# Hybrid decoder layer: rows transposed by DMAs issued on ScalarE in place of TensorE transposes

## What was changed

The steps `t0` and `t1` are gone, with their PSUM banks. ScalarE casts a tile as before, waits for its own cast and for the transposing DMA of the tile before (`m_tr`), and issues a DMA that reads HB and writes the transposed tile into HT0 or HT1. TensorE's projections and gate halves wait for `m_tr` of the block's fourth tile. `c1` of tiles 2 and 3 comes some steps earlier in `end_steps`; the other casts keep their places. The transposes of the 16 meta rows stay on TensorE.

```diff
--- before.py
+++ after.py
@@ -94,12 +94,12 @@
     nxt = b + 1 < nblk
     d = [[dn[n]] if dn else [] for n in range(22)]
     n0 = lambda kind, j: [(kind, b + 1, j)] if nxt else []
-    s = [("c1", b, 0), ("c1", b, 1)] + d[0] + [("ot", b, 3)] + d[1] + d[2] + [("op", b, 3), ("n1", b, 3)]
-    s += d[3] + [("t1", b, 0)] + d[4] + [("m1", b, 3), ("c1", b, 2)] + d[5] + [("t1", b, 1)] + n0("ln", 0) + d[6] + d[7]
-    s += [("c1", b, 3), ("t1", b, 2)] + n0("m0", 0) + d[8] + d[9] + n0("c0", 0) + [("t1", b, 3)] + d[10] + n0("ln", 1)
-    s += d[11] + n0("t0", 0) + d[12] + n0("m0", 1) + d[13] + n0("c0", 1) + n0("ln", 2) + d[14] + n0("t0", 1)
-    s += d[15] + n0("m0", 2) + n0("ln", 3) + d[16] + n0("c0", 2) + d[17] + n0("m0", 3) + d[18] + n0("t0", 2)
-    s += d[19] + n0("c0", 3) + d[20] + d[21] + n0("t0", 3)
+    s = [("c1", b, 0), ("c1", b, 1)] + d[0] + [("ot", b, 3)] + d[1] + d[2] + [("op", b, 3), ("n1", b, 3), ("c1", b, 2)]
+    s += d[3] + d[4] + [("m1", b, 3)] + n0("ln", 0) + d[5] + [("c1", b, 3)] + d[6] + d[7]
+    s += n0("m0", 0) + d[8] + d[9] + n0("c0", 0) + d[10] + n0("ln", 1)
+    s += d[11] + d[12] + n0("m0", 1) + d[13] + n0("c0", 1) + n0("ln", 2) + d[14]
+    s += d[15] + n0("m0", 2) + n0("ln", 3) + d[16] + n0("c0", 2) + d[17] + n0("m0", 3) + d[18]
+    s += d[19] + n0("c0", 3) + d[20] + d[21]
     return s
 
 
@@ -107,8 +107,7 @@
 
     casts = [("cf", 0, i) for i in range(NFC + NWD)]
     order = [("set", 0, 0), ("ml", 0, 0), ("lo", 0, 0), ("ln", 0, 0), ("m0", 0, 0), ("ln", 0, 1), ("m0", 0, 1), ("c0", 0, 0),
-             ("t0", 0, 0), ("ln", 0, 2), ("m0", 0, 2), ("c0", 0, 1), ("t0", 0, 1), ("ln", 0, 3), ("m0", 0, 3), ("c0", 0, 2),
-             ("t0", 0, 2), ("c0", 0, 3), ("t0", 0, 3)]
+             ("ln", 0, 2), ("m0", 0, 2), ("c0", 0, 1), ("ln", 0, 3), ("m0", 0, 3), ("c0", 0, 2), ("c0", 0, 3)]
     steps = [step for step, _ in front_steps(0)]
     steps += [("xl", 1, j) for j in range(4)] if nblk > 1 else []
     for j in range(4):
@@ -178,7 +177,7 @@
          "gp": lambda i: ("gu", i),
          "dn": lambda i: ("wd", i // 2)}
 NBANK = {"lo": 1, "k": 2, "vs": 1, "gl": 1, "lg": 1, "cu": 1, "q": 1, "qg": 1, "kg": 1, "vg": 2, "rg": 2, "kt": 1, "am": 1,
-         "o": 2, "ot": 1, "op": 2, "t0": 1, "t1": 1, "sc": 3, "pv": 1}
+         "o": 2, "ot": 1, "op": 2, "sc": 3, "pv": 1}
 NBANK_META = {"k": 1, "vs": 1, "gl": 1, "lg": 1, "cu": 1, "kg": 2, "vg": 1, "rg": 1}
 
 
@@ -257,8 +256,6 @@
     banks = bank_plan(order)
     lnn = numbered(order, ("ml", "ln", "n1", "n2"))
     htn = numbered(order, ("c0", "c1"))
-    for step, n in numbered(order, ("t0", "t1")).items():
-        assert htn[("c" + step[0][1],) + step[1:]] == n
     wslot = lambda step: wnum[(step[1],) + CHUNK[step[0]](step[2])]
     tok = lambda b, j: 4 * (b % 3) + j
 
@@ -331,19 +328,20 @@
             sem(n) for n in ("m_ln0", "m_lnc", "m_c16", "m_c32", "m_wg2", "m_aug", "m_btok", "m_wgl", "m_wout", "m_wof"))
         m_x = [sem(f"m_x{i}") for i in range(12)]
         m_out = [sem(f"m_out{i}") for i in range(12)]
+        m_tr = sem("m_tr")
         m_ws = [sem(f"m_ws{i}") for i in range(NS)]
         m_cast = [sem(f"m_cast{i}") for i in range(6)]
         m_wc = [sem(f"m_wc{i}") for i in range(NWI)]
         m_wb = [sem(f"m_wb{i}") for i in range(NWI)]
         m_meta = sem("m_meta")
...
@@ -527,7 +525,7 @@
                 tc = slice(i * 128, (i + 1) * 128)
                 bk = banks[step]
                 if kind in ("k", "vs", "q", "qg", "kg", "vg", "rg", "gl"):
-                    on.wait_ge(a_ht, htn[("c0", b, 3)] + 1)
+                    on.wait_ge(m_tr, 16 * (htn[("c0", b, 3)] + 1))
                 if kind == "lo":
                     on.wait_ge(m_c16, 16)
                     on.wait_ge(a_meta, 1)
@@ -536,15 +534,6 @@
                         ins = pe.transpose(out=PH[bk[0]][:, kk * 16:(kk + 1) * 16], in_=HB[1][0:16, kk * 128:(kk + 1) * 128],
                                            identity=IDB[0:16, 0:16])
                     ins.then_inc(p_meta, 1)
-                elif kind in ("t0", "t1"):
-                    n = htn[("c" + kind[1], b, i)]
-                    on.wait_ge(m_c16, 16)
-                    on.wait_ge(a_hb, n + 1)
-                    bank(bk[0], a_ht, n + 1)
-                    for kk in range(8):
-                        ins = pe.transpose(out=PH[bk[0]][:, kk * 128:(kk + 1) * 128], in_=HB[n % 2][:, kk * 128:(kk + 1) * 128],
-                                           identity=IDB)
-                    ins.then_inc(p_ht, 1)
                 elif kind == "k":
                     W = weights(step)
                     for k in range(2):
@@ -742,7 +731,7 @@
                 elif kind == "gg":
                     n = b * NFC + i
                     W = weights(step)
-                    on.wait_ge(a_ht, htn[("c1", b, 3)] + 1)
+                    on.wait_ge(m_tr, 16 * (htn[("c1", b, 3)] + 1))
                     o = bank(4 + 2 * (i % 2), d_sg, n + 1)
                     mm_group(o[:, :], [(W[:, kk * 128:(kk + 1) * 128], HT1[:, kk, :]) for kk in range(8)]).then_inc(p_gu, 1)
                 elif kind == "gp":
@@ -783,15 +772,19 @@
                 elif kind in ("c0", "c1"):
                     n = htn[step]
                     on.wait_ge(d_lo, lnn[("ln" if kind == "c0" else "n1", b, i)] + 1)
-                    on.wait_ge(p_ht, n - 1)
+                    dst = HT0 if kind == "c0" else HT1
+                    on.wait_ge(m_tr, 16 * (n - 1))
                     on.wait_ge(p_meta, 1)
                     act.activation(out=HB[n % 2][:], in_=TOK[tok(b, i)][:], func=AF.Copy).then_inc(a_hb, 1)
-                elif kind in ("t0", "t1"):
-                    n = htn[("c" + kind[1], b, i)]
-                    dst = HT0 if kind == "t0" else HT1
-                    on.wait_ge(p_ht, n + 1)
-                    act.activation(out=dst[:, :, i * 128:(i + 1) * 128], in_=PH[bk[0]].rearrange("p (k t) -> p k t", k=8),
-                                   func=AF.Copy).then_inc(a_ht, 1)
+                    on.wait_ge(a_hb, n + 1)
+                    on.wait_ge(m_tr, 16 * n)
+                    if kind == "c0":
+                        on.wait_ge(p_rg, 4 * b)
+                    else:
+                        on.wait_ge(p_gu, 44 * b)
+                        if b == 0 and i == 0:
+                            on.wait_ge(p_meta, 11)
+                    act.dma_start_transpose(out=dst[:, :, i * 128:(i + 1) * 128], in_=HB[n % 2][:]).then_inc(m_tr, 16)
                 elif kind == "k":
                     on.wait_ge(p_k, 2 * b + 1)
                     if b > 0:
```

More of the change, by code:

```diff
@@ L338, in build @@
         m_meta = sem("m_meta")
-        (p_meta, p_ht, p_k, p_vs, p_gl, p_lg, p_cu, p_q, p_qg, p_kg, p_vg, p_rg, p_kt, p_a, p_o, p_u, p_ot, p_op,
+        (p_meta, p_k, p_vs, p_gl, p_lg, p_cu, p_q, p_qg, p_kg, p_vg, p_rg, p_kt, p_a, p_o, p_u, p_ot, p_op,
          p_sc, p_pv, p_gu, p_dn) = (sem(n) for n in (
-            "p_meta", "p_ht", "p_k", "p_vs", "p_gl", "p_lg", "p_cu", "p_q", "p_qg", "p_kg", "p_vg", "p_rg", "p_kt", "p_a",
+            "p_meta", "p_k", "p_vs", "p_gl", "p_lg", "p_cu", "p_q", "p_qg", "p_kg", "p_vg", "p_rg", "p_kt", "p_a",
             "p_o", "p_u", "p_ot", "p_op", "p_sc", "p_pv", "p_gu", "p_dn"))
-        (a_set, a_meta, a_hb, a_ht, a_kp, a_k, a_glr, a_ge, a_sp, a_cu, a_q, a_tg, a_kh, a_sq, a_ot, a_pt, a_ptm, a_sg) = (
-            sem(n) for n in ("a_set", "a_meta", "a_hb", "a_ht", "a_kp", "a_k", "a_glr", "a_ge", "a_sp", "a_cu", "a_q", "a_tg", "a_kh",
+        (a_set, a_meta, a_hb, a_kp, a_k, a_glr, a_ge, a_sp, a_cu, a_q, a_tg, a_kh, a_sq, a_ot, a_pt, a_ptm, a_sg) = (
+            sem(n) for n in ("a_set", "a_meta", "a_hb", "a_kp", "a_k", "a_glr", "a_ge", "a_sp", "a_cu", "a_q", "a_tg", "a_kh",
                              "a_sq", "a_ot", "a_pt", "a_ptm", "a_sg"))
```

## The program it belongs to

```python
h = layer_norm(jnp.concatenate([meta, x], axis=1), ln_in_g, ln_in_b)
# per layer
mix = hybrid_mixer(h, w_in, b_in, ...)       # q,k,v | q,k,v,r,gate projections of h (1024 -> 2320);
                                             # window 128 attention || chunked GLA; then w_out (1024 -> 1024)
h = layer_norm(ALPHA * h + mix, ln1_g, ln1_b)
a = silu(h @ w_gate) * (h @ w_up)            # 1024 -> 2816
h = layer_norm(ALPHA * h + a @ w_down, ln2_g, ln2_b)
return h[:, N_META:]
```

## Where the time went without the edit

| | before |
|---|---|
| time, median of 3 runs | 2018.5 us (2017.15 to 2019.32) |
| the profiled execution | 2020.4 us, span of its slowest core 2018.9 us |
| TensorE matmul busy | 1756.2 us (87%) |
| VectorE / ScalarE / GpSimd busy | 1065.3 (53%) / 537.5 (27%) / 386.3 us (19%) |
| chain that ended last | PE 73%, DVE 10%, issue 6%, POOL 4%, DMA 4% |
| of it on the transposes (L545) | 1% |
| mean granted TensorE clock | 0.944 |
| HBM read / written | 240.60 / 38.80 MB |

### Its profile

The page is one execution under the profiler, slowest core; times in us unless marked ns, Lnnn a source line. Parts: engine busy times, 40 slices in busy tenths (PEclk is TensorE's granted clock), DMA queues, the critical chain, the costliest instruction groups (busy, mean ns, idle before and its releaser), DMA issues.

```text
span 2018.9 us, 27590 instructions; the slowest of 8 cores (2001.1 to 2018.9 us)
## 1 busy us (share of the span) xinstructions
PE 1756.2 (87%) x9354; PEld 853.5 (42%) x9354; DVE 1065.3 (53%) x1658; ACT 537.5 (27%) x1046; POOL 386.3 (19%) x367
## 2 busy tenths in 40 slices
PE   0966456989999899989999999999999899999994
PEld 0522223434453345534454345434554445444441
DVE  4154502566546655565646665566646665663634
ACT  2232311323412223222322233322322233322110
POOL 2023200222202211131202211132212211221101
PEclk9966677999999999999999999999999999999997
DMA  9933597422452233422442234422442234323541
GB/s 212 244 75 52 73 128 135 155 76 95 144 167 74 73 115 126 172 69 94 143 179 79 70 125 136 157 74 94 146 170 81 74 125 147 105 74 105 177 165 64
DMA packets 62345, 240.78 MB, mean 119 GB/s; under 512 B 7481, under 2 KB 7769, under 8 KB 61551
## 3 DMA queue, kind: packets, MB, share of 16 engines
q1 hardware_dynamic: 54962, 199.14, 29.5%
q0 software_dynamic: 7248, 39.88, 10.6%
HBM read 240.60 MB, written 38.80 MB: 138 GB/s over the span
## 4 chain that ended last, share of the span: by engine, by line
PE 73%; DVE 10%; issue 6%; POOL 4%; DMA 4%; another core or an unknown queue 1%; ACT 1%; DVEq 0%; SPq 0%; POOLq 0%; ACTq 0%
PE PB L521 45%; PE PB L763 15%; POOL PT L482 3%; DMA WS<-gu_s 3%; DVE RDEN L1079 3%; PE PB L731 2%; DVE OGB L1071 2%; PE PB L740 2%; PE PB L737 2%; PE PB L734 1%; DVE LNS L916 1%; DVE TOK L1112 1%; PE PB L545 1%; DVE LNS L917 1%; POOL LNS L468 1%
## 5 line engine op out<-in xcount | busy, mean ns | idle before, releaser
L521 PE MATMUL PB<-HT,WS 128*128 128x512 bf16 (+1 forms) x3712 | 881.6, 389 | 49.2 <-DMA WS<-gu_s 22.0
L521 PEld LDWEIGHTS PB<-HT,WS 128*128 128x128 bf16 (+1 forms) x3712 | 357.8, 102 | 485.7 <-issue 132.0
L763 PE MATMUL PB<-WS,AT 128*128 128x512 bf16 x1408 | 324.2, 381 | 23.4 <-DVE TOK L1112 12.9
L468 POOL TENSOR_TENSOR LNS<-LNS,C 128x1 f32<-128x1 f32 (+1 forms) x97 | 140.2, 1446 | 883.5 <-DVE LNS L921 883.5
L1095 DVE SCALAR_TENSOR_TENSOR SGF<-SGF,PB 128x512 f32<-128x512 f32 x176 | 120.7, 686 | 339.7 <-ACT SGF L906 339.7
L482 POOL TENSOR_TENSOR PT<-PT,C 128x512 bf16<-128x512 bf16 x126 | 167.1, 1340 | 559.9 <-ACT PT L895 538.8
L906 ACT ACTIVATE SGF<-PB 128x512 f32<-128x512 f32 x176 | 104.9, 596 | 471.7 <-PE PB L521 375.8
L763 PEld LDWEIGHTS PB<-WS,AT 128*128 128x128 bf16 x1408 | 135.1, 98 | 186.3 <-issue 40.6
L930 DVE SCALAR_TENSOR_TENSOR TOK<-TOK,LNS,LNC 128x1024 f32<-128x1024 f32 x96 | 140.9, 1467 | 31.9 <-POOL LNS L468 31.9
L1079 DVE RECIPROCAL RDEN<-PB 128x256 f32<-128x256 f32 x64 | 112.4, 1757 | 70.0 <-PE PB L740 70.0
L1103 DVE SCALAR_TENSOR_TENSOR AT<-SGF,PB 128x512 bf16<-128x512 f32 x176 | 119.9, 681 | 46.7 <-PE PB L521 44.3
(11 more groups left out here) (136 smaller groups left out, 1587.3 us busy)
## 6 DMA issues: line engine op xcount, KB each, us to landing
WS<-gu_s SPq DMA_DIRECT2D x176, 512.0 KB, 3.4
WS<-wd_s SPq DMA_DIRECT2D x88, 512.0 KB, 3.3
WS<-wi_s SPq DMA_DIRECT2D x63, 512.0 KB, 4.7
TOK<-x SPq DMA_DIRECT2D x32, 512.0 KB, 8.4
out<-TOK POOLq DMA_DIRECT2D x32, 512.0 KB, 4.6
gu_s<-w_gu POOLq DMA_DIRECT2D x22, 512.0 KB, 8.1
wd_s<-w_fd POOLq DMA_DIRECT2D x11, 512.0 KB, 30.2
LNC<-lnv SPq DMA_DIRECT2D x6, 512.0 KB, 28.6
```

Of the source, the lines that this page charges most:

```text
L468: pool.tensor_tensor(out=L[:, 14:15], in0=L[:, 14:15], in1=C32[0:L.shape[0], C_NH:C_NH + 1], op=ALU.pow).then_inc(g_rs, 1)
L521: ins = pe.matmul(o, lhsT=l, rhs=r, start=(idx == 0), stop=(idx == n - 1))
L763: ins = pe.matmul(PB[4 + j][:, :], lhsT=AT[:, fc, j * 128:(j + 1) * 128], rhs=W[:, w0:w0 + 512], start=(fc == 0), stop=(fc == NFC - 1))
```

## Expected

The prediction took TensorE to bound the part of the kernel that the change touches. Its terms, -28.8 + 6 + 4 + 7 = -12 us, gave 2006 us, with a range of 1993 to 2100 us.

## Measured

New time over old: 1.0425, so slower.

The change made the kernel slower: 2104 us in place of 2018.4 us, a ratio of 1.0425 with a 95% interval of 1.04 to 1.045. The profiled execution took 2103.58 us; the span of its slowest core, core 4 as before, is 2102.0 us, 83.1 us more than the 2018.9 us before.

What follows compares the result with a forecast made beforehand.

Steps and rivals of the forecast that it cites:

- the cost at the start: First block's set-up, DMA engines full: the last transpose takes about 8.4 us in place of some 2.6, costing 6 us.
- the end of block 0: Transposes at block 0's end have no down projection to hide behind and pay 3 to 4 us.
- The rival that was named: Down projections: transposes of 8.4 us or more, PE waits 15 us in seven blocks, about 2100 us; slower had chance 0.45.
- the estimate of 4 to 5 us: Down projections of a block: each transposing DMA takes 4 to 5 us, which just hides in 6 us each.
- small waits before the later projections: Before the seven later fronts, small waits cost another 7 us in all.
- the delay of OGT: Down projection: ScalarE has about 5 us before evacuating OGT, so one wait for a transpose fits in between.
- The gain: Down projections: eight transposes of 0.45 us per tile leave TensorE's chain, 28.8 us over 64 tiles, all of it saved.

## Review

### Why the prediction was wrong

The prediction was 2006 us, a gain of 12 us, in a range that ended at 2100; the kernel takes 2104 us.

**The main cause.** The first twelve of the 64 transposing DMAs run in the phase in which GpSimd's queue casts the weights from fp32 to bf16, and an engine served the queues in turns, packet by packet. A transpose is 1056 packets of about 250 bytes; in 20 us of the worst wait it moved 128 of them and the casts also 128, of 16 KB each. It landed after 83.3 us, when the casts had ended, against a median of 4.4. With these twelve tiles transposed on TensorE again, and block 0's last steps in their old order, the kernel took 2009.7 us, 0.9965 of the time before (0.9939 to 0.9991): the whole loss is theirs. With packets of the feed-forward casts cut to 1 KB, at the same bytes per microsecond, a transpose beside the casts landed after 21 us and the kernel took 2064.0 us.

**The step that failed: the cost at the start.** The prediction took the contended load of a plain 512 KB DMA, 8.4 us, for the last transpose and charged 6 us. The four transposes landed after 48.2, 18.0, 2.7 and 2.7 us, and the first projection came at 106.36 us instead of 50.86: 55.5 us. A load of 512 KB is 144 packets of 3.6 KB, a transpose of half the bytes 1056: it has far more turns to wait for. The first landing took turns with the casts and with SyncE's loads (308 and 304 packets to its 307 in 10 us), the second ran beside SyncE's loads alone; how the 55.5 us divide between the two, no run tells. The prediction also counted only the last of four that run in series, though it had said that the engines are full there. The Trainium skill states the turns by packet ("DMA: Bandwidth & Descriptors", section "Queues, rings and completion order"), and the trace agrees, 128 packets to 128; with the size of the packets in hand it would have pointed the right way.

**The second step that failed: the end of block 0.** It was charged 3 to 4 us, for a lack of matmuls to hide behind. The stretch up to the first projection of block 1 grew by 89.8 us, 80 of them one landing beside the back-to-back casts of the last feed-forward weights. 50.1 us came back right after: TensorE no longer waited 41.8 us for loads of weights that had run beside those casts, and its busy time fell by 9.1 us at a higher granted clock. The profile of before already showed what a DMA pays there: a load of 512 KB landed after 67.5 us, and casts and loads moved 127 packets each in 20 us. The prediction's two prices for a plain DMA, 3.3 and 8.4 us, are medians over the whole run, in which such landings don't show.

With only the first four tiles back on TensorE the kernel took 2056.9 us, so the start is worth some 47 us of the loss and the end of block 0 the rest, some 38.

**The rival that was named** put the time at 2100 us by transposes of 8.4 us in every block. The time is close by coincidence, the mechanism is not the one that cost it: in the later blocks they land in 4.4 us at the median, the estimate of 4 to 5 us held, and the wait of TensorE for HT there is 1.0 us in all. ScalarE's wait between two issues delayed OGT, another tile that it evacuates for TensorE, as the prediction had looked at, by little: TensorE waited 7.5 us for it in all, 1.6 before. The 7 us charged for small waits before the later projections were that 1.0 us; the delay of OGT took 5.9.

**The gain: right in sign, too large.** The transposes were read as 28.8 us on the chain, 23.4 us of it (52 tiles at 0.45 us) from the first down projection on. That part of the span shrank by 12.1 us; less the 7 us charged for small waits, the forecast for it was 16.4. In the down-projection stretches, from their first matmul to their last, the profiled core did get faster, 322.9 us for seven of them against 343.6. Two of these stretches, before and after (start and end, length in us, then PE, PEld, DVE, ACT and POOL busy, granted clock, DMA share, GB/s):

```profile
468.10:517.20 49.10, 45.73 (x256) 22.10 (x255) 26.45 (x43) 13.65 (x14) 7.27 (x5) 1.00 0.37 118
700.20:753.00 52.80, 49.06 (x256) 23.43 (x255) 26.44 (x43) 13.54 (x14) 7.27 (x5) 0.94 0.33 110
```
```profile
563.30:609.30 46.00, 42.62 (x197) 18.75 (x195) 26.42 (x43) 7.88 (x8) 7.27 (x5) 1.00 0.70 166
789.00:835.60 46.60, 42.78 (x197) 18.72 (x195) 25.63 (x41) 7.88 (x8) 7.28 (x5) 1.00 0.64 166
```

At the full clock a stretch lost about 3 us of PE busy time and 1 to 3 us of its length, not eight times 0.45 (3.6 us); one of those before, the second shown, ran at a granted clock of 0.94. The seven stretches between them, with projections, attention and gate and up halves, became 8.6 us longer (1148.6 against 1140.0 us), though their work is the same. One of before and the one that answers to it:

```profile
753.00:929.10 176.10, 166.72 (x909) 82.05 (x907) 105.15 (x162) 52.57 (x115) 38.36 (x35) 0.99 0.34 117
```
```profile
835.60:1014.40 178.80, 169.42 (x902) 82.73 (x902) 106.34 (x166) 50.71 (x113) 38.34 (x35) 0.97 0.32 116
```

The longer ones have a lower granted clock: 0.97 or less in four of six after, in two of six before. Whether the change causes that, no run here tells. With the second transpose issued behind the evacuation of OGT the wait for OGT fell from 4.5 to 1.6 us, but the time (2008.5 against 2009.7 us) not beyond its uncertainty. So of the 11.3 us that the gain falls short, 2.7 lie in the down-projection stretches and 8.6 in the stretches between them, and why the latter grew stays open.

### What to carry to other kernels

Cost a DMA by its packets beside the packets of the queues that run with it, not by its bytes: each small packet can wait for a large one, as long as the other queue has any. Look at every place where the new DMA runs, the set-up phase above all, and at what DMAs already pay there, not at their median over the run; here 52 of 64 transposes paid and the other 12 cost, net, eight times what those gained (95.2 against 12.1 us). Moving work from TensorE to DMAs only in the phases in which no large casts are in flight keeps the gain, small as it is (0.35% here, by the ratio).

### What the runs showed of the hardware

A transposing DMA of a 128x1024 bf16 tile, SBUF to SBUF, landed in 2.7 us when nothing else ran and in 4.4 us at the median, and issuing it took 1.25 us of ScalarE's queue. While two of them ran alone the profile shows 286 to 295 GB/s through most of each; the Trainium skill ("Advanced Engine Details and Errata", section "X-Bar Transpose (TRN2)") expects 350 to 400, which these two did not reach. With packets of about 1 KB in the casts' queue, two of them went for each packet of the transpose (2072 to 1056), with 16 KB one (128 to 128); no run shows why the turns differ.
